# Hybrid decoder block on 8 cores: two input weights loaded as f32 and cast on VectorE, the first tile's probabilities normalised by ScalarE

### What is the reference?

```python
h = rmsnorm(x, g_mix_pre)
u, q, k, v, gates = split(h @ w_in + b_in)          # 512, 512, 128, 128, 2048 columns
y_pool = multiscale_pool(u, w_pool, pool_scale)      # trailing means over 2, 4, 8, 16 tokens, minus u, then w_pool
q, k = partial_rotary(q), partial_rotary(k)          # 16 of 64 columns of each head
y_attn = window_attention(q, k, v, sinks)            # 8 heads, 2 kv heads, window 128, a sink logit per head
g = sigmoid(gates)
merged = g[:1024] * (y_pool @ w_branch_pool) + g[1024:] * (y_attn @ w_branch_attn)
x = x + rmsnorm(merged @ w_out, g_mix_post)
x = x + rmsnorm(square(relu(rmsnorm(x, g_mlp_pre) @ w_up)) @ w_down, g_mlp_post)
```

### What does the change do?

`w_qkv` is read as f32 by SyncE's queue in two halves, behind the first block of x and `gpre`, into memory that `wmix[1..4]` takes later; VectorE casts each half. `w_u` comes the same way behind the four blocks of x, into the place of `wmix[5..]`, and VectorE casts it after `qkv(0, 2)`. GpSimd's loads of `wmix` start earlier, and the second and sixth wait for those casts. `bqkv` moves ahead of `sink8`. The rotary tables are computed in one pass for sine and cosine, behind the first norm. Two one-element activations call for the Sin and the Exp function early. `invc` is made later. Tile 0's `prob_norm` moves from GpSimd (one instruction) to ScalarE (four).

```diff
+    wqkv_f = at("wqkv_f", [128, 8, 768], F32, zone_mix + 6144)
+    wu_f = at("wu_f", [128, 8, 512], F32, zone_mix + 5 * 6144)
 # SyncE
         load_x(0, 0)
         const(gpre[:], g_mix_pre.partition_broadcast(128), "c_gpre")
+        for half in range(2):
+            sp.dma_start(out=wqkv_f[:, half * 4:half * 4 + 4, :], in_=w_qkv[:, half * 4:half * 4 + 4, :])...
         load_x(0, 1)
+        const(bqkv[:], b_qkv.partition_broadcast(128), "c_qkv")
         const(sink8[:], attn_sinks.partition_broadcast(128), "c_sink")
-        const(bqkv[:], b_qkv.partition_broadcast(128), "c_qkv")
         load_x(0, 2)
         load_x(0, 3)
+        sp.dma_start(out=wu_f[:], in_=w_u).then_inc(*inc("w_u", by=16))
 # TensorE
-            if n == 0 and b == 0:
-                pe.wait_ge(*ge("w_qkv"))
             for k in range(8):
+                if n == 0 and b == 0 and k % 4 == 0:
+                    pe.wait_ge(*ge("c_dve", "wqkv", k // 4))
...
-                    pe.wait_ge(*ge("w_u"))
+                    pe.wait_ge(*ge("c_dve", "wu"))
...
         h_transposes(0, 0)
+        qkv(0, 0)
         h_transposes(0, 1)
-        qkv(0, 0)
         qkv(0, 1)
 # ScalarE
+        sc.activation(out=cost[:, 0, 0:1], in_=mhalf[:], func=AF.Sin).then_inc(*inc("c_act", "first"))
         pre_square(0, 0)
+        copy_hT(0, 0)
         pre_square(0, 1)
-        copy_hT(0, 0)
+        sc.wait_ge(*ge("c_dve", "ang"))
+        sc.wait_ge(*ge("c_act", "first"))
+        sc.activation(out=sint[:], in_=ang[:, 0, :, :], func=AF.Sin).then_inc(*inc("c_act", "sint"))
+        sc.activation(out=cost[:], in_=ang[:, 1, :, :], func=AF.Sin).then_inc(*inc("c_act", "cost"))
+        sc.activation(out=prob[:, 0, 0:1], in_=mhalf[:], func=AF.Exp).then_inc(*inc("c_act", "exp"))
+        pre_square(0, 2)
         copy_hT(0, 1)
-        pre_square(0, 2)
...
         copy_hT(0, 3)
+        prob_norm(0, 0)
...
         pre_square(1, 1)
+        prob_norm(0, 1)
...
-                if 0 < a < NT:
+                if a < NT and (t >= 0 or fo > 1):
                     prob_norm(a, fo)
 # VectorE
         norm(0, 0)
+        ve.wait_ge(*ge("w_qkv0"))
+        same("c_dve", "wqkv", 0, as_=after(ve.tensor_copy(out=wqkv[:, 0:4, :], in_=wqkv_f[:, 0:4, :])))
+        ... # angk and ang, sine and cosine together: 5 instructions of 128x256 in place of 12 of 128x128
+        ve.wait_ge(*ge("w_qkv1"))
+        same("c_dve", "wqkv", 1, as_=after(ve.tensor_copy(out=wqkv[:, 4:8, :], in_=wqkv_f[:, 4:8, :])))
...
         qkv(0, 2)
+        ... # invc, moved here from ahead of norm(0, 1)
+        ve.wait_ge(*ge("w_u"))
+        same("c_dve", "wu", as_=after(ve.tensor_copy(out=wu[:], in_=wu_f[:])))
 # GpSimd
-        po.dma_start(out=wqkv[:], in_=w_qkv).then_inc(*inc("w_qkv", by=16))
-        po.dma_start(out=wu[:], in_=w_u).then_inc(*inc("w_u", by=16))
...
         root(PRE, 0, 1, "presq", EPS)
+        cast_mix(0)
...
-        prob_norm(0, 0)
-        cast_mix(0)
+        cast_mix(1)
         rope(0, 2)
         root(PRE, 1, 0, "presq", EPS)
         rope(0, 3)
-        prob_norm(0, 1)
         root(PRE, 1, 1, "presq", EPS)
-        cast_mix(1)
+        cast_mix(2)
...
-                if t < 0 and fo > 1:
-                    prob_norm(a, fo)
...
-                if t < 0 and fo < 6:
-                    cast_mix(2 + fo)
+                if t < 0 and fo < 5:
+                    cast_mix(3 + fo)
```

More of the change, by code:

```diff
@@ L33 @@
     "h", "qkvp", "cp", "sk", "nm", "ptm", "rec", "y_last", "t12", "mixn", "x1", "h2", "diff", "win_d", "act", "ffn", "c_dve",
-    "rs", "win", "halo", "pn_first", "merged", "rope", "y", "c_pool")
+    "rs", "win", "halo", "merged", "rope", "y", "c_pool")
 class Events:
@@ L186, in build_once @@
     maskf = pt_flat[:, 128:384].rearrange("p (a b) -> p a b", a=2)
[L187 to L192, removed]
+    ang = pt_flat[:, 384:640].rearrange("p (s a b) -> p s a b", s=2, a=16)
+    angk = pt_flat[:, 640:896].rearrange("p (s a b) -> p s a b", s=2, a=16)
+    posf = pt_flat[:, 896:912]
+    posi = pt_flat[:, 912:928].bitcast(I32)
+    invi = pt_flat[:, 928:944].bitcast(I32)
     pa = es.enter_context(nc.psum_tensor("pa", [128, 1024], F32))
@@ L212, in build_once @@
         ev.sem[name] = es.enter_context(nc.semaphore(name))
-    dma_events = ["c_gpre", "c_qkv", "c_sink", "c_small", "c_gains", "w_qkv", "w_u", "w_out", "gpost2"]
+    dma_events = ["c_gpre", "c_qkv", "c_sink", "c_small", "c_gains", "w_qkv0", "w_qkv1", "w_u", "w_out", "gpost2"]
     dma_events += ["w_mix%d" % f for f in range(8)] + ["cast%d" % c for c in range(16)] + ["wl%d" % c for c in range(16)]
@@ L233, in of_half @@
         return t8.rearrange("p (kv h g) -> p h kv g", kv=2, h=2)[:, h, :, :]
-    def normed(a, hs):
-        return ("pn_first" if a == 0 else "pn", a, hs)
     def block(a, hs):
@@ L343, in sync_program @@
         const(gpre[:], g_mix_pre.partition_broadcast(128), "c_gpre")
+        for half in range(2):
+            sp.dma_start(out=wqkv_f[:, half * 4:half * 4 + 4, :], in_=w_qkv[:, half * 4:half * 4 + 4, :]).then_inc(*inc("w_qkv%d" % half, by=16))
         load_x(0, 1)
+        const(bqkv[:], b_qkv.partition_broadcast(128), "c_qkv")
         const(sink8[:], attn_sinks.partition_broadcast(128), "c_sink")
-        const(bqkv[:], b_qkv.partition_broadcast(128), "c_qkv")
         load_x(0, 2)
         load_x(0, 3)
+        sp.dma_start(out=wu_f[:], in_=w_u).then_inc(*inc("w_u", by=16))
         const(bug[:], b_ug, "c_small", "bug")
@@ L539, in prob_transposes @@
             take(6, "ptm", a, hs, 1)
-            pe.wait_ge(*ge(*normed(a, hs)))
+            pe.wait_ge(*ge("pn", a, hs))
             for j in range(4):
@@ L743, in exps @@
             if a > 0 or hs > 0:
-                sc.wait_ge(*ge(*normed(*divmod(a * 8 + hs - 1, 8))))
+                sc.wait_ge(*ge("pn", *divmod(a * 8 + hs - 1, 8)))
             for j in range(4):
@@ L750, in prob_norm @@
             sc.wait_ge(*ge("rec", a, hs))
-            sc.wait_ge(*ge("pt_mm", *divmod(a * 8 + hs - 1, 8)))
+            if (a, hs) != (0, 0):
+                sc.wait_ge(*ge("pt_mm", *divmod(a * 8 + hs - 1, 8)))
             for j in range(4):
@@ L781, in x1_square @@
                           accum_out=stat(MLP, t, b, 0)).then_inc(*inc("x1sq", t, b))
-        for name, tab in (("sint", sint), ("cost", cost)):
-            sc.wait_ge(*ge("c_dve", name))
-            sc.activation(out=tab[:], in_=angt, func=AF.Sin).then_inc(*inc("c_act", name))
+        sc.wait_ge(*ge("c_pool", "mhalf"))
+        sc.activation(out=cost[:, 0, 0:1], in_=mhalf[:], func=AF.Sin).then_inc(*inc("c_act", "first"))
         pre_square(0, 0)
+        copy_hT(0, 0)
         pre_square(0, 1)
-        copy_hT(0, 0)
+        sc.wait_ge(*ge("c_dve", "ang"))
[4 more added lines that the diff above has]
+        pre_square(0, 2)
         copy_hT(0, 1)
-        pre_square(0, 2)
         qk_evict(0, 0)
@@ L1017, in vector_program @@
             inv_freq = float(np.float32(ROPE_THETA) ** np.float32(-(2.0 * n) / 16.0))
-            after(ve.tensor_scalar(out=ang[:, :, n], in0=posf, scalar1=inv_freq, scalar2=None, op0=ALU.mult))
+            after(ve.tensor_scalar(out=ang[:, 0, :, n], in0=posf, scalar1=inv_freq, scalar2=None, op0=ALU.mult))
+        after(ve.tensor_scalar(out=ang[:, 1, :, :], in0=ang[:, 0, :, :], scalar1=float(np.pi / 2), scalar2=None, op0=ALU.add))
         c1 = 6.28125
         c2 = float(2.0 * np.pi - 6.28125)
[L1021 to L1030, removed]
@@ L1031, in vector_program @@
-        norm(0, 0)
+        norm(0, 0)
+        ve.wait_ge(*ge("w_qkv0"))
+        same("c_dve", "wqkv", 0, as_=after(ve.tensor_copy(out=wqkv[:, 0:4, :], in_=wqkv_f[:, 0:4, :])))
+        after(ve.tensor_scalar(out=angk, in0=ang, scalar1=float(1.0 / (2.0 * np.pi)), scalar2=MAGIC, op0=ALU.mult, op1=ALU.add))
+        after(ve.tensor_scalar(out=angk, in0=angk, scalar1=-MAGIC, scalar2=None, op0=ALU.add))
+        after(ve.scalar_tensor_tensor(out=ang, in0=angk, scalar=-c1, in1=ang, op0=ALU.mult, op1=ALU.add))
@@ L1032, in vector_program @@
+        after(ve.scalar_tensor_tensor(out=ang, in0=angk, scalar=-c2, in1=ang, op0=ALU.mult, op1=ALU.add))
+        same("c_dve", "ang", as_=after(ve.tensor_scalar(out=ang, in0=ang, scalar1=3.1415925, scalar2=-3.1415925,
+                                                        op0=ALU.min, op1=ALU.max)))
+        ve.wait_ge(*ge("w_qkv1"))
+        same("c_dve", "wqkv", 1, as_=after(ve.tensor_copy(out=wqkv[:, 4:8, :], in_=wqkv_f[:, 4:8, :])))
         ve.wait_ge(*ge("c_pool", "mask"))
@@ L1035, in vector_program @@
         after(ve.tensor_scalar(out=maskc[:], in0=maskp[:], scalar1=-1.0, scalar2=1.0, op0=ALU.mult, op1=ALU.add))
+        ve.wait_ge(*ge("c_act", "sint"))
         same("c_dve", "nsin", as_=after(ve.tensor_scalar(out=nsin[:], in0=sint[:], scalar1=-1.0, scalar2=None, op0=ALU.mult)))
[L1037 to L1042, removed]
         norm(0, 1)
@@ L1051, in vector_program @@
         qkv(0, 2)
+        ve.wait_ge(*ge("c_pool", "inv"))
```

(17 more changed lines are left out.)

### What does the profiler show before the change?

One profiled execution on the slowest core, in us unless ns is written; L12 is line 12 of the kernel. 1 busy time (PEld: TensorE's weight loads), 2 busy tenths in 40 slices (PEclk: granted clock), 3 DMA queues, 4 the chain that ended last, 5 costly groups with the idle time before them and its releaser, 6 DMA issues.

```text
span 1637.3 us, 25391 instructions; the slowest of 8 cores (1631.4 to 1637.3 us)
## 1 busy us (share of the span) xinstructions
PE 1564.2 (96%) x7928; PEld 719.0 (44%) x7928; DVE 691.3 (42%) x1113; ACT 611.2 (37%) x1558; POOL 471.1 (29%) x632
## 2 busy tenths in 40 slices
PE   3679999999999999899999999999999999999998
PEld 2334444444444444344444444444444444444443
DVE  4547575757575756535204123033042241330321
ACT  3448575756575647424203113022031131220320
POOL 2545555555464645231020020110200201102001
PEclk9889999999999999999999999999999999999999
DMA  7794576777786643668522021130220211301101
GB/s 184 132 164 104 171 126 166 101 203 105 178 139 157 122 108 86 199 164 271 131 78 52 27 84 19 52 77 1 73 57 15 76 40 39 90 1 52 52 1 65
DMA packets 103010, 162.24 MB, mean 99 GB/s; under 512 B 64096, under 2 KB 64096, under 8 KB 101856
## 3 DMA queue, kind: packets, MB, share of 16 engines
q1 hardware_dynamic: 100128, 132.81, 29.2%
q0 software_dynamic: 2752, 27.79, 12.0%
HBM read 125.45 MB, written 65.01 MB: 116 GB/s over the span
## 4 chain that ended last, share of the span: by engine, by line
PE 87%; POOL 4%; issue 3%; DVE 2%; DMA 2%; ACT 1%; SPq 0%; DVEq 0%; POOLq 0%; ACTq 0%
PE ps L678 13%; PE pb L567 12%; PE pa L699 7%; PE pv L678 7%; PE pt L678 7%; PE pa L698 7%; PE pa L582 6%; PE pb L699 6%; PE pb L698 6%; PE pb L475 3%; PE pa L596 2%; PE pa L597 2%; PE ps L504 2%; DMA bqkv<-b_qkv 2%; PE pb L476 1%
## 5 line engine op out<-in xcount | busy, mean ns | idle before, releaser
L1132 DVE TENSOR_TENSOR act<-rl 128x512 bf16<-128x512 f32 x256 | 190.1, 747 | 220.0 <-ACT rl L868 219.0
L1162 POOL TENSOR_SCALAR stats<-stats 128x1 f32<-128x1 f32 x127 | 30.2, 238 | 797.1 <-ACT tmp L883 694.1
L567 PE MATMUL pb<-hT,wmix 128*128 128x512 bf16 x1024 | 242.9, 382 | 3.9 <-ACT gt L738 2.9
L678 PE MATMUL ps<-h2T,wup 128*128 128x512 bf16 x1024 | 231.5, 379 | 0.0
L699 PE MATMUL pa<-wdn,act 128*128 128x512 bf16 x512 | 194.3, 380 | 0.0
L698 PE MATMUL pa<-wdn,act 128*128 128x512 bf16 x512 | 194.2, 379 | 0.0
L699 PE MATMUL pb<-wdn,act 128*128 128x512 bf16 x480 | 182.2, 380 | 0.0
L698 PE MATMUL pb<-wdn,act 128*128 128x512 bf16 x480 | 182.1, 379 | 0.0
L678 PEld LDWEIGHTS ps<-h2T,wup 128*128 128x128 bf16 x1024 | 100.1, 98 | 120.9
L567 PEld LDWEIGHTS pb<-hT,wmix 128*128 128x128 bf16 x1024 | 93.4, 98 | 111.7 <-issue 18.4
L1221 POOL TENSOR_TENSOR merged<-gt 128x512 bf16<-128x512 f32 x64 | 83.5, 1305 | 200.6 <-DVE gt L955 193.7
(11 more groups left out here) (167 smaller groups left out, 2246.8 us busy)
## 6 DMA issues: line engine op xcount, KB each, us to landing
xres<-x SPq DMA_DIRECT2D x36, 512.0 KB, 4.8
x_d<-xres SPq DMA_DIRECT2D x32, 512.0 KB, 3.4
xb<-x_d SPq DMA_DIRECT2D x32, 512.0 KB, 3.3
y<-xb SPq DMA_DIRECT2D x31, 512.0 KB, 2.6
xin<-x SPq DMA_DIRECT2D x28, 512.0 KB, 5.1
h_d<-h2b SPq DMA_DIRECT2D x32, 256.0 KB, 2.8
s_wup<-w_up POOLq DMA_DIRECT2D x16, 512.0 KB, 13.2
s_wdn<-w_down POOLq DMA_DIRECT2D x16, 512.0 KB, 10.3
```

What stands on the lines that cost most here:

```text
L567: m = pe.matmul(bank[2 + i], lhsT=wmix[:, fo, c0:c0 + 128], rhs=hT[:, t % 3, k, :], start=k == 0, stop=k == 7)
L678: m = pe.matmul(bank[4 + j % 4], lhsT=wup[:, j, k, :], rhs=h2T[:, t % 2, k, :], start=k == 0, stop=k == 7)
L1132: ve.tensor_tensor(out=act[:, j, :], in0=r, in1=r, op=ALU.mult).then_inc(*inc("act", t, j))
```

### What were the times without the change?

| | |
|---|---|
| time, median of 3 runs | 1637.56 us (1636.03 to 1639.82) |
| profiled execution: its own time / span of its slowest core | 1638.46 / 1637.3 us |
| PE busy | 1564.2 us (96%) |
| DVE / ACT / POOL busy | 691.3 / 611.2 / 471.1 us (42 / 37 / 29%) |
| PE tenths in the first four of 40 slices | 3, 6, 7, 9 |
| granted TensorE clock, tenths, same slices | 9, 8, 8, 9 |
| share of the chain that ended last | PE 87%, POOL 4%, issue 3%, DVE 2%, DMA 2%, ACT 1% |

### Faster or slower?

Run time stayed within half a per cent, up by 0.26%.

The changed kernel takes 1642.91 us, the median of 8 runs (1640.96 to 1645.21); the kernel before, beside it, 1637.56 us. The ratio is 1.0026, 95% interval 1.0014 to 1.0039: slower by 0.26%, some 4 us, where 9 us of gain were forecast. The profiled execution took 1643.92 us; its spans lie between 1633.8 and 1642.9 us.

A forecast was written before the change was run, and what follows sets the result against it. The lead-in's start was taken as bound by loads, with TensorE back to back from about 118 us. Terms 6 + 1 + 4 - 2 = 9 us of gain gave 1628.5 us, range 1621 to 1635.

The forecast's parts named there:

- Normalising on ScalarE: Tile 0's attention: taking the norm out of GpSimd's order, behind windows of 1.06 us, gains 4 us over six half blocks.
- The early start: Lead-in: with the loads reordered, VectorE's first qkv eviction comes near 22 to 23 us, 6 us earlier.
- ScalarE's table load: Lead-in: the 1.28 us table load ahead of ScalarE's first exponentials leaves the chain, a gain of 1 us.
- VectorE's casts: Lead-in, VectorE: the cast of w_u (at most 5.1 us) and invc ahead of the fourth qkv eviction lose 2 us.
- One for one to the end: From about 118 us TensorE runs back to back, so the lead-in's gain or loss reaches the end nearly one for one.
- The other side: Tile 0's attention: late w_u holds VectorE, ScalarE becomes the chain; eats the 9 us, adds 5, 1643 us; slower 0.07.

### Why was the prediction wrong?

The prediction said 9 us of gain; measured were about 4 us of loss (ratio 1.0026). The main cause is the step that was forecast as a gain of 4 us: normalising tile 0's probabilities on ScalarE. In the kernel before, this edit alone makes the time 1.0020 times as long (1.0008 to 1.0031), about 3.3 us, the mean span of the eight cores 2.7 us longer, and the first gate matmul, where the lead-in ends, 3.4 us later. Putting the norms back on GpSimd in the changed kernel takes its ratio from 1.0026 to 1.0006; with `invc` and the cast of `w_u` at earlier places on VectorE in both, the same step separates 1.0023 (1.0012 to 1.0035) from 0.9998 (0.9987 to 1.0010).

In the profiled execution of the changed kernel, against that of the kernel before (means of eight cores), the first eviction of a qkv product by VectorE comes 5.3 us sooner; 2.7 us of that are lost by the second eviction, 3.3 us go between the third and the fourth, and 3.5 us in the stretches behind it where ScalarE normalises. With 0.4 us that comes back at the end, the first gate is 3.9 us late.

**Normalising on ScalarE, forecast at 4 us of gain: wrong in sign.** The prediction saw the wait on GpSimd (the norm behind windows of 1.06 us) and took it off the chain, without following what the norm would stand in front of on ScalarE. There the exponentials, the copy of the transposed h (hT), the four norm instructions (1.28 us together, where GpSimd's one took 1.03) and the evictions of the transposed q and k (qT, kT) run one behind the other, and the next transposes of probabilities wait for the kT eviction too. Tile 0's attention runs in eight half blocks, and three of them, 2, 4 and 6, have such evictions behind the norm. At half block 2, where GpSimd's windows had delayed the norm, the new wait is as long as the old one (about 3 us): no gain. At half block 4 it is 3.85 us, before 3.17. At half block 6, where GpSimd had been free, the transposes wait 3.0 us for the kT eviction instead of 1.9, and the qkv product behind them runs slower (5.2 us, before 4.2). With that single norm back on GpSimd the stretch from the seventh to the eighth qkv eviction falls from 12.9 to 10.6 us, below the 10.8 of before. More than the wait returns, since the product behind it runs in 4.0 us again instead of 5.2. In the kernel with only the norms moved the three stretches are 0.9 us longer (fourth to fifth eviction, with the two norms ahead of the loop), 0.4 (sixth to seventh) and 2.1 (seventh to eighth), together the 3.4 us by which its first gate is late.

**The early start, forecast at 6 us: right in mechanism and nearly in size at its place, half gone one product later.** The first eviction moved from 29.3 to 24.0 us (means of eight cores), free of the wait for `bqkv`, and the hardware queue ran at about 310 GB/s as reckoned. But by the second eviction 2.6 us were left. The prediction ended its sum at the first eviction. The second product starts 3.9 us sooner than before, not 5.3, and runs longer: 4.8 us in the mean, before 3.0. It waits for the copy of the second block's transposed h (hT), which the change put behind a square that needs a later load; with the copy ahead of that square the second eviction came 0.8 us sooner, so the slower product is the larger part.

**ScalarE's table load, forecast at 1 us of gain: true but unseen.** It no longer stands ahead of the exponentials (it runs at 21.6 us, while ScalarE would be waiting for x); but the third eviction is ahead by the same 2.6 us as the second, so nothing was added there.

**VectorE's casts, forecast at 2 us of loss: too small at its place, not at the end.** The casts are cheaper than the bound (1.76 us for 3,072 columns, 2.29 for 4,096), but with `invc` and its small steps the fourth eviction went from 4.6 to 7.9 us behind the third: 3.3 us. Moving these two pieces of work to earlier places brought the first gate of the profiled execution 3.1 us forward with the norms on ScalarE and 1.6 us with them on GpSimd. In the time neither was seen (1.0023 against 1.0026; 0.9998 against 1.0006), and over all executions the mean span fell by 0.3 us (1636.8 to 1636.5, in two series of runs) and by 1.3 us (1633.9 to 1632.7). So at the end the term is not shown to be over the forecast 2 us.

**One for one to the end: nearly so for the mean of the cores, not shown for the slowest.** The MLP takes 900.2 to 900.4 us on every core, and most cores take about 622 us from the first gate to it. With the norms on GpSimd and `invc` and the cast of `w_u` earlier, the first gate came 2.2 us sooner than in the kernel before and the mean span was 1.7 us shorter, but the time, that of the slowest core, stayed at 0.9998. Two things on record can stand between: in some executions one core loses 6 to 8 us to a late transposed load and then sets the time alone, and the kernels with early loads reach the first gate with the cores further apart (5.1 to 7.1 us, before 4.0). How much either takes is not shown.

**The other side was named, with another reason.** The prediction's way to a slower time (1643 us) had ScalarE becoming the chain of tile 0's attention, and a late `w_u`; the first happened, the second did not: `w_u` had landed when VectorE came to it. That its 1643 us and the measured 1642.9 agree is luck. With the norms on GpSimd, those two pieces of VectorE's work earlier and the hT copy ahead of the waiting square, what is left of the change is worth 0.10% (ratio 0.9990, 0.9981 to 0.9999), about 2 us of the 6; the mean span is 1.7 us shorter with that copy moved and without.

### What carries over to other kernels?

Moving work off an engine on the chain is worth the wait that it ends only if the engine that takes it has nothing behind it that the same consumer waits for: write down the new engine's order from the last event on the chain to the next one, and add the moved piece there. Follow an early start through two or three stages, since the next load or the next order of work takes it back. When the metric is the slowest of several cores, compare the means of the cores stage by stage as well as the time.

### What did the runs show of the hardware?

The cast of `w_u` on VectorE held up GpSimd: a one-column power that took 0.57 us in the kernel before took 2.69 us and ended 0.4 us after the cast (GpSimd, changed kernel; the cast ran from 44.86 to 47.15 us).

```profile
44.90 2.69 POOL L1178 TENSOR_TENSOR stats<-stats,mhalf 128x1 f32<-128x1 f32 x1 [0.24 <-POOL stats L1175]
```

The Trainium skill, "SBUF — State Buffer", section "SBUF: two separate sides", says that a VectorE instruction in a mode that uses two ports and a GpSimd instruction lock a shared pair of ports, each for the whole instruction, while the other blocks; this trace agrees. It cost nothing here: GpSimd's next instruction began at 49.14 us, after 1.56 us of waiting for a qkv eviction.

TensorE's pace differs between cores of one execution. A qkv product of 16 matmuls takes 2.8 us at the higher of its two levels (2.4 GHz) and up to 5.3 where part or all of it runs at the lower (1.2 GHz). In the changed kernel the second product, behind a wait of 2.74 us on the slowest core, took 4.4 to 5.3 us on the eight cores, the third 2.8 to 4.4, and the fourth 2.8 on all eight. The granted clock of a window does not always say so. In the changed kernel's windows (the last three numbers are the granted clock, the DMA share and GB/s) it reads 1.00 between 20 and 30 us, while the chain steps 0.43 us for 512 columns there, twice the 0.22 of the higher level (eight in 1.73 us, at 133.65 us); between 70 and 80 us it reads 0.50.

```profile
20.00:30.00 10.00, 6.05 (x24) 2.86 (x25) 4.91 (x10) 5.09 (x9) 3.98 (x9) 1.00 1.02 290
...
70.00:80.00 10.00, 5.80 (x27) 2.82 (x28) 5.94 (x14) 7.80 (x29) 6.53 (x7) 0.50 0.57 113
```

```profile
28.48 0.43 PE pb L476
...
133.65 1.73 PE pb L568 x8
```

ScalarE needs 0.38 to 0.44 us for 128x128 with a scale from memory (the norms of the changed kernel), and four of them in a row take 1.28 us, no cheaper than GpSimd's single instruction of 1.03 us. The Trainium skill, "ScalarE: Activation LUTs", section "What ACT_TABLE_LOAD costs", gives about 280 ns plus 0.833 ns a column for an instruction with one operand of a value per partition, by which an estimate for 128 columns is 387 ns; the trace agrees.
